# First mixer: the running decay sums as six products of 512 columns, and the order around them

### What is the reference?

```python
ad = jnp.moveaxis((dt * a).reshape(...), 2, -1)      # a = -exp(a_log), 6 heads, 2 chunks
a_cs = jnp.cumsum(ad, axis=-1)                       # running decay sums
lmat = jnp.exp(segsum(ad))                           # exp(a_cs[l] - a_cs[s]) for l >= s, else 0
y_diag = jnp.einsum("bcgjls,bcsgjp->bclgjp", cb[:, :, :, None] * lmat, xdt)
```

### What was edited?

Sums from products made by GpSimd, and a new order.

The repeated column no longer stands on the stationary side. GpSimd multiplies the triangle by each head's decays for both chunks (128 x 512 for two heads; once for the decays' high part in fp32r, once for the rest), six products in all. TensorE sums them over the partitions with a stationary operand whose elements are all -0.5, in two one-pass products of 512 columns per bank, and ScalarE's Relu has the scale 2.0 in place of -1.0. The products lie in the buffer fr (and 512 new columns, fr_more), which the mixer's own outputs use later. TensorE's heads move from `decay_sums` to behind conv_tile(6). The recurrence's gates no longer wait for the decay steps; the heads wait for the sigmoids, and the output products for the decay steps. On ScalarE the decay steps and their exponential go behind the gates' work, and one table load drops out. On GpSimd both inverse roots of the spatial branch and the six products stand ahead of the gains. On VectorE two small operations are added (the decays' high and low part).

```diff
--- before.py
+++ after.py
@@ -275,6 +275,7 @@
         self.raw = sb("raw", [P, RAW, 1024])
         self.wh, self.wl = sb("wh", [P, RING, 1024], F32R), sb("wl", [P, RING, 1024], F32R)
         self.fr = sb("fr", [P, 2560], F32R)
+        self.fr_more = sb("fr_more", [P, 512], F32R)
         self.const = sb("const", [P, CONST_COLS])
         self.params = sb("params", [P, max(P1_COLS, P2_COLS)])
         self.gpre = self.C("gpre").rearrange("p (e k) -> p e k", e=len(STAGES))
@@ -362,6 +363,9 @@
         self.sp = m.then(5, 15)
         self.neg_a = m.then(6)
         self.ad, self.cs = m.then(12), m.then(12)
+        self.ad_h, self.ad_l = m.then(12), m.then(12)
+        self.sums_h = m.fr[:, 0:1536]
+        self.sums_l = [m.fr[:, 1536:2048], m.fr[:, 2048:2560], m.fr_more[:, :]]
         self.dec, self.ecs = m.then(6), m.then(6)
         self.slope = m.then(2, 3)
         self.yss = m.then(2, 3)
@@ -761,19 +765,19 @@
             pe.matmul(m.acc[1][1][:, 0:12], m.C("upper"), m1.ad, start=True, stop=True)
             pe.matmul(m.acc[1][1][:, 16:22], m.C("later"), m1.ad[:, 0:6], start=True, stop=True).then_inc(
                 *done("sums", l))
-            for h in range(6):
-                bank = (m.acc[0][0], m.acc[0][1], m.acc[1][0])[h // 2]
-                for c in range(2):
-                    at = T * (h % 2) + P * c
-                    p = pe.matmul(bank[:, at:at + P], m1.ad[:, 6 * c + h:6 * c + h + 1].broadcast_to([P, P]),
-                                  m.C("upper"), start=True, stop=True)
+
+        def decay_heads():
+            pe.wait_ge(*G.at("sums in", l))
+            pe.wait_ge(*A.at("sigmoids", l))
+            minus_half = m.minus_half[:, 0:1].bitcast(F32R).broadcast_to([P, P])
+            for b, bank in enumerate((m.acc[1][0], m.acc[0][0], m.acc[0][1])):
+                pe.matmul(bank[:, :], minus_half, m1.sums_h[:, 512 * b:512 * b + 512], start=True, stop=False)
+                p = pe.matmul(bank[:, :], minus_half, m1.sums_l[b], start=False, stop=True)
             p.then_inc(*done("heads", l))
 
         def lru_gates():
             for n in REC:
                 pe.wait_ge(*V.at(f"conv{n}", l))
-            for g in range(3):
-                pe.wait_ge(*A.at(f"relu{g}", l))
             for n in range(6):
                 w = m.p1(("w_r", "w_i")[n // 3])[:, (n % 3) * P:(n % 3 + 1) * P]
                 bank = (m.acc[0][0], m.acc[0][1], m.acc[1][0])[n // 2]
@@ -844,7 +848,8 @@
             k = OUT1_ORDER[n]
             if n == 0:
                 pe.wait_ge(*V.at("sg low", l))
-                pe.wait_ge(*A.at("sigmoids", l))
+                for g in (2,) if t else (0, 1):
+                    pe.wait_ge(*A.at(f"relu{g}", l))
             if n == 2:
                 pe.wait_ge(*V.at("lru low", l))
             if n == 5:
@@ -895,6 +900,7 @@
         conv_tile(5)
         spatial()
         conv_tile(6)
+        decay_heads()
         turn_spatial()
         conv_tile(7)
         conv_tile(8)
@@ -1485,7 +1491,7 @@
                 bank = (m.acc[0][0], m.acc[0][1], m.acc[1][0])[h // 2]
                 for c in range(2):
                     at = T * (h % 2) + P * c
-                    a = go(m1.diff[:, h, tok(c)], bank[:, at:at + P], ACT.Relu, scale=-1.0,
+                    a = go(m1.diff[:, h, tok(c)], bank[:, at:at + P], ACT.Relu, scale=2.0,
                            bias=m1.cs[:, 6 * c + h:6 * c + h + 1])
             a.then_inc(*done(f"relu{g}", l))
 
@@ -1615,7 +1621,7 @@
         split(1)
         gate(2)
         gelu_vu(1)
-        table(EXP)
+        table(SIGMOID)
         split(1)
         split(1)
         conv_first(1)
@@ -1623,12 +1629,7 @@
         split(1)
         load_gain(e)
         conv_first(2)
-        decay_steps(2)
-        decay_steps(0)
-        decay_steps(1)
         conv_first(3)
-        decays()
-        table(SIGMOID)
         split(1)
         split(1)
         conv_first(4)
@@ -1640,9 +1641,13 @@
         split(1)
         decay_rates()
         decay_ends()
+        decay_steps(2)
         sg_high()
         conv_first(7)
         roots()
+        decay_steps(0)
+        decay_steps(1)
+        decays()
         table(SILU)
         silu_bc()
         conv_first(8)
@@ -2179,8 +2184,12 @@
             vec.wait_ge(*A.at("neg_a", l))
             stt(m1.ad.rearrange("p (c h) -> p c h", c=2), sp[4][:, 0:12].rearrange("p (c h) -> p c h", c=2),
                 -1.0, each(m1.neg_a, 2), ALU.mult, ALU.mult).then_inc(*done("ad", l))
+            vec.wait_ge(*own("ad", l))
+            ts(m1.ad_h.bitcast(F32R), m1.ad, 1.0, None, ALU.mult).then_inc(*done("ad high", l))
             ts(m1.slope[:, 0, :], sp[4][:, 12:15], -8.0, None, ALU.mult)
             ts(m1.slope[:, 1, :], sp[4][:, 12:15], 8.0, None, ALU.mult).then_inc(*done("slope", l))
+            vec.wait_ge(*own("ad high", l))
+            tt(m1.ad_l, m1.ad, m1.ad_h, ALU.subtract).then_inc(*done("ad low", l))
 
         def decay_sums():
             vec.wait_ge(*E.at("sums", l))
@@ -2754,14 +2763,31 @@
             tt(by_head(m.p1("w_s"), 4), by_head(m.p1("w_s"), 4), each(m.C("upper"), 4), ALU.mult).then_inc(
                 *done("w_s", l))
 
-        def v_gain(t):
+        def v_rms(t):
             pool.wait_ge(*V.at(f"var{t}", l))
             inverse_root(m1.rstd[:, t, 1:2], m1.rstd[:, t, 0:1]).then_inc(*done(f"rstd{t}", l))
+
+        def v_gain(t):
             pool.wait_ge(*V.at(f"vn{t}", l))
             v = m1.vu[:, t, 0:256]
             tt(v, v, m.p1("ln_g"), ALU.mult).then_inc(*done(f"v gain{t}", l))
             pool.wait_ge(*s.pool.at(f"v gain{t}", l))
             tt(v, v, m.p1("ln_b"), ALU.add).then_inc(*done(f"vn{t}", l))
+
+        def sums_in():
+
+            pool.wait_ge(*V.at("ad low", l))
+
+            def under(out, heads, ad):
+                n = heads.stop - heads.start
+                return tt(out.rearrange("p (h c n) -> p h c n", h=n, c=2),
+                          m.C("upper").unsqueeze(1).unsqueeze(1).broadcast_to([P, n, 2, P]),
+                          ad.rearrange("p (c h) -> p h c", c=2)[:, heads, :].unsqueeze(3).broadcast_to([P, n, 2, P]),
+                          ALU.mult)
+            for b, heads in enumerate((slice(4, 6), slice(0, 2), slice(2, 4))):
+                under(m1.sums_h[:, 512 * b:512 * b + 512], heads, m1.ad_h)
+                a = under(m1.sums_l[b], heads, m1.ad_l)
+            a.then_inc(*done("sums in", l))
 
         def gated(t):
             pool.wait_ge(*V.at(f"y{t}", l))
@@ -2808,6 +2834,9 @@
         x_rms(e, 0)
         post_rms(e, 1)
         x_rms(e, 1)
+        v_rms(0)
+        v_rms(1)
+        sums_in()
         v_gain(1)
         v_gain(0)
         lru_gated_input()
```

### What did one profiled run look like?

The page is one execution under the profiler, slowest core; times in us unless marked ns, Lnnn a source line. Parts: engine busy times, 40 slices in busy tenths (PEclk is TensorE's granted clock), DMA queues, the critical chain, the costliest instruction groups (busy, mean ns, idle before and its releaser), DMA issues.

```text
span 1885.0 us, 25018 instructions
## 1 busy us (share of the span) xinstructions
PE 1875.1 (99%) x8974; PEld 1572.7 (83%) x8974; DVE 1573.3 (83%) x3072; ACT 1099.6 (58%) x1812; POOL 153.5 (8%) x193
## 2 busy tenths in 40 slices
PE   9999999999999999999999999999999999999999
PEld 7888998888888898888888888888888888888887
DVE  7997789888898768998799878689878987858986
ACT  6554876555555586655555556555555555656553
POOL 1120030000000013000000014000000000600000
PEclk9999999999999999999999999999999999999999
DMA  6765545655566553566466645356555664536653
GB/s 246 239 219 179 193 129 186 217 197 174 197 230 212 167 191 124 200 205 197 161 214 213 202 143 185 112 184 201 201 166 179 215 211 148 180 112 192 204 196 111
DMA packets 97787, 350.25 MB, mean 186 GB/s; under 512 B 10880, under 2 KB 12032, under 8 KB 97408
## 3 DMA queue, kind: packets, MB, share of 16 engines
q1 hardware_dynamic: 95184, 340.13, 54.5%
q10 hardware_dynamic: 2448, 8.53, 1.3%
q0 software_dynamic: 32, 0.00, 0.0%
HBM read 347.57 MB, written 1.05 MB: 185 GB/s over the span
## 4 chain that ended last, share of the span: by engine, by line
PE 93%; DVE 3%; ACT 2%; DMA 1%; issue 1%; POOL 0%; SPq 0%; ACTq 0%; DVEq 0%
PE ps_gu L480 18%; PE ps_gu L482 18%; PE ps_gu L481 18%; PE ps_acc L480 10%; PE ps_acc L482 10%; PE ps_acc L481 10%; PE ps_gu L726 1%; PE ps_gu L727 1%; PE ps_gu L728 1%; DVE sb_wl L1932 1%; PE ps_acc L500 1%; ACT sb_wh L1261 0%; DMA sb_raw<-stream 0%; PE ps_gu L1074 0%; PE ps_acc L1035 0%
## 5 line engine op out<-in xcount | busy, mean ns | idle before, releaser
L480 PE MATMUL ps_gu<-sb_wh,sb_xh 128*128 128x512 f32 (+2 forms) x1592 | 620.6, 390 | 0.3
L482 PE MATMUL ps_gu<-sb_wh,sb_xl 128*128 128x512 f32 (+2 forms) x1592 | 617.1, 388 | 0.0
L481 PE MATMUL ps_gu<-sb_wl,sb_xh 128*128 128x512 f32 (+2 forms) x1592 | 616.7, 387 | 0.0
L1257 ACT ACTIVATE sb_wh<-sb_raw,sb_const 128x512 fp32r<-128x512 f32 x344 | 247.7, 720 | 285.8 <-DMA sb_raw<-stream 158.1
L1994 DVE STREAM_TRANSPOSE sb_scratch<-sb_scratch 32x128 f32<-32x128 f32 x1280 | 387.6, 303 | 24.8
L1932 DVE TENSOR_TENSOR sb_wl<-sb_raw,sb_wh 128x1024 fp32r<-128x1024 f32 (+2 forms) x296 | 352.2, 1222 | 22.9 <-ACT sb_wh L1261 20.3
L480 PEld LDWEIGHTS ps_gu<-sb_wh,sb_xh 128*128 128x128 f32 x1592 | 299.0, 188 | 60.2 <-DVE sb_xl L1980 1.0
L482 PEld LDWEIGHTS ps_gu<-sb_wh,sb_xl 128*128 128x128 f32 x1592 | 298.8, 188 | 60.2
L481 PEld LDWEIGHTS ps_gu<-sb_wl,sb_xh 128*128 128x128 f32 x1592 | 299.0, 188 | 58.4
L1261 ACT ACTIVATE sb_wh<-sb_raw 128x1024 fp32r<-128x1024 f32 (+2 forms) x296 | 302.4, 1042 | 66.4 <-DMA sb_raw<-stream 30.3
L1927 DVE SCALAR_TENSOR_TENSOR sb_wl<-sb_raw,sb_const,sb_wh 128x512 fp32r<-128x512 f32 x344 | 258.6, 752 | 92.8 <-ACT sb_wh L1258 92.3
(11 more groups left out here) (279 smaller groups left out, 1580.5 us busy)
## 6 DMA issues: line engine op xcount, KB each, us to landing
sb_raw<-stream SPq DMA_DIRECT2D x620, 512.0 KB, 4.4
sb_raw<-stream SPq DMA_DIRECT2D x8, 416.0 KB, 4.1
sb_raw<-stream SPq DMA_DIRECT2D x8, 390.0 KB, 3.6
sb_scratch<-stream SPq DMA_DIRECT2D x6, 512.0 KB, 8.2
sb_gpost<-post_gains ACTq DMA_DIRECT2D x6, 512.0 KB, 6.0
sb_params<-params ACTq DMA_DIRECT2D x2, 1128.5 KB, 7.7
sb_scratch<-gain_rows ACTq DMA_DIRECT2D x4, 512.0 KB, 5.5
sb_raw<-stream SPq DMA_DIRECT2D x4, 384.0 KB, 3.0
```

Source lines behind the costliest of these rows:

```text
L480: pe.matmul(out, xh, wh, start=start, stop=False)
L481: pe.matmul(out, xh, wl, start=False, stop=False)
L482: return pe.matmul(out, xl, wh, start=False, stop=stop)
L1257: go(m.wh[:, u % RING, 0:512], m.unit(u)[:, 0:512], ACT.Copy, scale=m.gpre[:, e, k:k + 1])
```

### What were the times without the change?

| | us |
|---|---|
| median of 3 runs | 1886.27 (1885.74 to 1886.91) |
| the profiled execution's own time | 1886.38 |
| its span, first to last instruction | 1885.0 |
| TensorE matmul busy | 1875.1 (99%) |
| VectorE busy | 1573.3 (83%) |
| ScalarE busy | 1099.6 (58%) |
| GpSimd busy | 153.5 (8%) |

### What was predicted before the run?

The prediction took TensorE, busy for 99% of the span, as the bound. A shift of +0.3, new products of 1.38 and a wait of 1.6 us made +3.3 us a pass: 1886.4 + 6.6 = 1893.0 us, range 1887.5 to 1897.0.

### Faster or slower?

Run time stayed within half a per cent, up by 0.37%.

After: 1893.58 us, median of 6 runs (1890.94 to 1894.54). Before, on the same chips: 1886.55 us, median of 6 runs (1885.74 to 1887.16). Ratio 1.0037, 95% interval 1.0027 to 1.0047: slower by 7.0 us. The forecast was 1893.0 us, range 1887.5 to 1897.0. That the sum came out within 0.6 us is partly luck: two of its terms were wrong, with opposite signs, and the profile shows both. The profiled execution took 1894.54 us, at the slow end of those six.

The account below looks back on a forecast made before the run.

Parts of the forecast that it names:

- First wait: At conv_tile(3) behind the two sums: TensorE waits 2.0 us for VectorE's taps to free the PSUM bank.
- the shift to the gates: Start of the recurrence's gates after the tiles behind the sums: taken as -0.45 us against before.
- The clock: TensorE's granted clock, read as 0.999: taken to be at the 2.4 GHz level throughout.
- rival b: Clock falls behind a new wait, two tiles at half clock: 5.8 us more a pass, 1904.6 us; 4%.
- Second wait: At the spatial products: TensorE waits 0.7 us for GpSimd's gated values, its products taken at 1.29 us each.
- the meetings: GpSimd's work beside VectorE's two-SBUF-tensor subtractions: one waits for the other, three of 1.15 us add 3.45 us.
- Rival (a): GpSimd's product form is slow, 2.41 us each: shift +6.9 us, a pass +9.9 us, 1906.2 us; 9%.
- New products: TensorE's six one-pass products of 512 columns at the later place: 0.23 us apart, 1.38 us a pass.
- Third wait: At the scores: TensorE waits 1.6 us for ScalarE's moved decay work, 13.36 us against 11.77, however late the start.
- rival (c): At the scores, ScalarE's tail isn't what ends last: a pass costs +0.9 us, 1888.3 us, not slower; 11%.
- Sum: A pass: shift +0.3, new products 1.38, wait at the scores 1.6, making +3.3 us; twice +6.6 us.
- Rival (d): TensorE's saving stays whole, bank behind the sums free in time, no other wait: -1.3 us a pass, 1883.8 us; 6%.

Follow-up runs that it names:

- experiment 4: Changed kernel with the exponential of the decays over 128 of its 1536 columns only; 1892.73 us, 1.0033 of before.
- experiment 3: Changed kernel with the heads' sums as before's twelve fp32 products at the new place, GpSimd's six products left out; 1895.75 us, 1.0047 of before.
- experiment 10: Changed kernel with GpSimd's three high products reading other operands, to time the product by operand form; one run, 1894.66 us.
- experiment 6: Kernel before with the twelve heads' products replaced by three of 6 columns, nothing moved; 1887.78 us, 1.0007 of before.
- experiment 2: Changed kernel with conv_tile(4) ahead of conv_tile(3), ScalarE's and VectorE's taps following, each with its splits; 1900.46 us, 1.0076 of before.
- experiment 5: Changed kernel with GpSimd's six products made twice; 1908.88 us, 1.0118 of before; its rival, the queue already pacing the pass, said 1905.8 us.
- experiment 1: Changed kernel with eight useless 512-column products filling TensorE's wait behind the two sums; 1894.32 us, 1.0039 of before.
- experiment 7: Changed kernel with conv_tile(4) ahead of conv_tile(3), two splits of ScalarE and VectorE behind conv_tile(3)'s taps; 1890.32 us, 1.0021 of before.
- experiment 8: As experiment 7, new products ahead of conv_tile(6), decay steps right behind the tanhs, one split moved later on ScalarE and VectorE; 1895.39 us, 1.0045 of before.
- experiment 9: As experiment 8, with one of ScalarE's three splits behind silu_x moved behind y_squares(0) and state_out(); 1892.08 us, 1.003 of before.

### Why the forecast held, and which steps of it didn't

**First wait: right.** 1.86 us for 2.0, released by VectorE's taps. Without a fall of the clock the shift to the gates is -0.41 us in one pass (experiment 4, second), for -0.45, but +0.09 and +0.01 us in two others (experiments 3 and 10), where the next tile waits for conv2. The forecast had put that tap at 0.05 us behind what TensorE wanted; it stands behind a split whose transfer comes late in some passes.

**The clock: the step that failed.** The forecast held the 2.4 GHz level throughout and gave a fall (rival b) 4%, at 5.8 us a pass, with two tiles at half speed. In the changed kernel's profile it fell in both passes, 3.4 us long, and cost 0.8 to 1.25 us each. The mechanism was put too low and its price too high. "No row of before shows a fall after such a wait" holds for the rows shown, but before has no wait of that length, so they could not speak against it; and its trace does have a fall behind a shorter one, at 7.2 us.

In every profile of this case, taken together: behind the wait of 1.86 us at the tile the clock fell in 7 of 10 passes, behind that of 1.4 us (experiment 6) in both, behind 2.13 us once of once, with those above 4 us (experiments 2 and 5) in all four; behind waits of 1.14 us or less in this mixer never; and behind the 1.57 to 1.61 us at the scores never, in twelve passes. Neither did it fall behind the 1.36 to 1.48 us in the second mixer, at 1621 to 1626 us (experiments 1, 6 and 10). In the twelve passes in which TensorE stood idle for less than 0.3 us at that place (before, experiments 1, 2, 7, 8 and 9) it never fell there. So by these counts the idle stretch is needed, but its length alone doesn't settle it; what else does is open.

The mean clocks of the changed kernel's six runs say a little more: 1.000, so no fall, at 1890.94 and 1892.99 us; 0.999 at 1892.58 and 1894.16; 0.998, as in the profile with its two falls, at 1894.34 and 1894.54. Even without a fall the kernel is thus 4 us or more above before's median. What the falls add to the whole time is not shown: experiment 1 had none in five runs and took 1894.32 us.

The Trainium skill, "TensorE: Matmul & The Clock Gate", section "Part 1: The HAM clock gate", says that the gate's own timing runs free of the kernel's, so that the same kernel measures differently from run to run. Experiments 3, 4 and 10 are in line with that, each with the same wait in both passes, one with a fall and one without; that the gate's timing is what decides, no run here shows.

**Second wait: not there, 0.75 us a pass too much.** Two terms were mis-sized, by 1.6 us each. GpSimd's product: 1.29 us taken, 1.02 measured in a row. And the meetings: 3.45 us added for three of VectorE's subtractions in full, 1.84 us measured in the first pass (0.98 on the sixth product, 0.86 on the last gain). That 242.3 us, which the forecast named as the end with no meeting at all, is what was measured is chance: two meetings and quicker products. The row of 1.29 us, taken as the bound from below, was no bound: the column repeated innermost makes the product cheaper (experiment 10). The long row with such an operand (1.81 us for 384 columns) overlapped a subtraction in every profile of this case, so it was never seen alone; the new products, 1.05 us alone and 2.03 us beside a subtraction, say that the meeting made it long. Rival (a) falls by the same measurement.

**A meeting makes a one-input instruction wait too, but it costs GpSimd little.** VectorE's normalisation took 0.40 us in the earlier trace rows, alone, and here 1.14 us beside GpSimd's sixth product: it ended at 238.95 us, 0.15 us after that product. The Trainium skill, "SBUF — State Buffer", section "SBUF: two separate sides", says that the shared port pair is held for a whole instruction, also against a VectorE instruction with one input in a two-port mode; on VectorE's side the trace agrees. GpSimd's 2.03 us for 1.05 is the subtraction's doing: in experiment 7 a product (at 231.37 us) takes 2.03 us beside a subtraction and taps from PSUM, with no normalisation near. The product that follows a normalisation takes 1.10 us for 1.04 (at 233.70 us in the changed kernel). So the 0.6 us that the prediction worked out for two normalisations was some 0.1 us, and with GpSimd's 4 us of slack it cost nothing.

**New products: right.** 250.09 to 251.49 us, six 0.23 us apart: 1.40 us for 1.38.

**Third wait: right.** 1.59 us for 1.6; ScalarE's way 13.34 us for 13.36. Experiment 4's trace shows that ScalarE's tail makes it, which settles rival (c). That it holds however late the start is, experiment 7 bears out: scores 2.4 us earlier, the wait 1.57 us.

**Sum.** With the shift of -0.41 us a pass is -0.41 + 1.39 + 1.59 = +2.57 us; measured are 3.82, and 1.25 us lie between them. In the first pass they are the fall's: ScalarE's split waited only 0.21 us there. In the second the split waited 1.01 us, so TensorE would have waited at the next tile even at full clock, and the fall's own part is an estimate of 0.8 us, from experiments 3 and 10. The forecast had 6.6 us in two passes, with 1.5 us in a second wait that wasn't there; the profile had 7.64, with 2.5 us in falls and in that tap. Without the second wait and without a fall the forecast would have been 1891.5. It ended near the mark because the two errors nearly cancel.

**Rival (d), the whole saving:** experiment 6 rules it out. The block could not give its 2.68 us, since a hole of some 2 us lies under it.

### What carries over to other kernels?

Work of a bound engine that stands between two uses of one buffer may be filling a wait: before taking it away, count from the rows when the buffer comes free, since only what reaches beyond that point can be saved (here 0.6 of 2.7 us by the count, 0.4 measured at best), and a hole opened there can cost clock as well. Work moved "later" on a helper engine is charged for all that exceeds the bound engine's own way to the next product; compare the two ways from their common start. When an in-order queue is reordered, look at each transfer that it waits for: experiments 2 and 8 got their longest waits from a split that stood waiting for its DMA ahead of a tap or an eviction, and putting that split behind it (7 and 9) took the wait away. And a time that comes out as forecast proves no term: here, and in experiment 5 for its rival, the number fitted and the reasons did not.

### What the hardware did that I had not expected

- The granted clock fell to 0.50 for 3.4 us behind an idle stretch of 1.86 us in a stage where TensorE is otherwise busy throughout, starting 1.3 us after the stretch had ended (0.1 us after it in experiment 3, 1.4 in experiment 6). In that time 16 products stand 0.213 us apart in place of 0.12, which is 1.5 us; the price was 0.8 to 1.25 us, since TensorE at full speed runs into another wait sooner (0.42 us at the next tile, in the first pass of experiment 10, where the clock held).
- The fall came in some passes and not in others of one execution, with the same wait.
- GpSimd's 128x512 product costs 1.05 to 1.09 us with an operand repeated along the innermost columns and 1.26 us without; beside one of VectorE's subtractions of two SBUF tensors the first takes 2.03 us.
